# Other slots for twelve projection units beside the dilated and memory attention

**Trace summary.** One profiled execution on the slowest core, in us unless ns is written; L12 is line 12 of the kernel. 1 busy time (PEld: TensorE's weight loads), 2 busy tenths in 40 slices (PEclk: granted clock), 3 DMA queues, 4 the chain that ended last, 5 costly groups with the idle time before them and its releaser, 6 DMA issues.

```text
span 617.9 us, 12108 instructions
## 1 busy us (share of the span) xinstructions
PE 600.6 (97%) x4945; PEld 556.9 (90%) x4945; DVE 315.1 (51%) x654; ACT 280.4 (45%) x573; POOL 97.2 (16%) x182
## 2 busy tenths in 40 slices
PE   7999999999999999999979999999999999999996
PEld 5999999888999999999968887789999999998774
DVE  3862213696514884575425656457645445235342
ACT  4964444576446423434444546455622422322142
POOL 2000100000013224556552422100000000010000
PEclk8899999999999999999979999999999999999999
DMA  8426443220235765777454534123442442251012
GB/s 302 148 73 236 140 150 124 69 69 2 69 112 193 245 201 181 229 230 242 150 172 135 163 103 153 46 70 103 124 134 85 137 132 74 69 195 48 0 37 102
DMA packets 58442, 81.02 MB, mean 131 GB/s; under 512 B 4602, under 2 KB 48178, under 8 KB 58131
## 3 DMA queue, kind: packets, MB, share of 16 engines
q1 hardware_dynamic: 49538, 54.54, 27.3%
q0 software_dynamic: 8848, 25.71, 13.3%
HBM read 72.99 MB, written 7.24 MB: 130 GB/s over the span
## 4 chain that ended last, share of the span: by engine, by line
PE 86%; DVE 4%; ACT 4%; DMA 3%; issue 1%; SPq 0%; POOL 0%; ACTq 0%; POOLq 0%
PE pj L773 19%; PE pj L774 19%; PE pj L775 18%; PE pt_bank L883 3%; PE ps L773 2%; PE po_bank L926 2%; PE ps L774 2%; PE ps L775 2%; PE ps L784 2%; PE ps L865 2%; DMA out<-stage 2%; PE po_bank L909 1%; DVE w_lo L1531 1%; PE ps L1148 1%; PE ps L1149 1%
## 5 line engine op out<-in xcount | busy, mean ns | idle before, releaser
L773 PE MATMUL pj<-xh,w_hi 128*128 128x260 f32 x1024 | 294.9, 288 | 0.1
L774 PE MATMUL pj<-xh,w_lo 128*128 128x260 f32 x1024 | 289.9, 283 | 0.0
L775 PE MATMUL pj<-xl,w_hi 128*128 128x260 f32 x1024 | 289.7, 283 | 0.0
L773 PEld LDWEIGHTS pj<-xh,w_hi 128*128 128x128 f32 x1024 | 193.6, 189 | 5.4 <-issue 3.8
L774 PEld LDWEIGHTS pj<-xh,w_lo 128*128 128x128 f32 x1024 | 193.6, 189 | 0.2
L775 PEld LDWEIGHTS pj<-xl,w_hi 128*128 128x128 f32 x1024 | 193.6, 189 | 0.0
L1531 DVE TENSOR_TENSOR w_lo<-w_raw,w_hi 128x1024 fp32r<-128x1024 f32 x76 | 90.4, 1221 | 138.4 <-ACT w_hi L1182 138.4
L1182 ACT ACTIVATE w_hi<-w_raw 128x1024 fp32r<-128x1024 f32 x76 | 76.9, 1049 | 0.0
L1253 ACT ACTIVATE gate<-pj 128x260 f32<-128x260 f32 x44 | 17.0, 387 | 69.1 <-PE pj L775 69.1
L1310 ACT ACTIVATE work<-pt_bank 128x512 f32<-128x512 f32 (+3 forms) x40 | 21.2, 531 | 19.3 <-PE pt_bank L883 18.5
L1253 ACT ACTIVATE region<-pj 128x260 f32<-128x260 f32 x28 | 10.8, 385 | 42.3 <-PE pj L775 42.3
(11 more groups left out here) (355 smaller groups left out, 964.9 us busy)
## 6 DMA issues: line engine op xcount, KB each, us to landing
w_raw<-in_w_in SPq DMA_DIRECT2D x64, 512.0 KB, 4.0
ring<-in_cache_diff_kv POOLq DMA_DIRECT2D x24, 256.0 KB, 3.5
out<-stage SPq DMA_DIRECT2D x19, 256.0 KB
w_raw<-in_w_out SPq DMA_DIRECT2D x8, 512.0 KB, 4.6
ring<-in_cache_mem_kv POOLq DMA_DIRECT2D x12, 256.0 KB, 3.7
w_raw<-in_w_mem_kv SPq DMA_DIRECT2D x4, 512.0 KB, 7.0
region<-in_x_prompt SPq DMA_DIRECT2D x4, 512.0 KB, 9.3
q_all<-q_rows POOLq DMA_DIRECT2D x8, 256.0 KB, 3.6
```

The costliest lines, as they stand in the source:

```text
L773: pe.matmul(out, wh, mh, start=(i == 0), stop=False)
L774: pe.matmul(out, wl, mh, start=False, stop=False)
L775: last = pe.matmul(out, wh, ml, start=False, stop=(i == n - 1))
```

**Starting point.**

| | before |
|---|---|
| median of 3 runs (lowest, highest) | 616.09 us (615.51, 617.85) |
| span of the profiled execution | 617.9 us |
| TensorE busy | 600.6 us (97%) |
| VectorE busy | 315.1 us (51%) |
| ScalarE busy | 280.4 us (45%) |
| share of TensorE in the chain that ended last | 86% |
| stage BM in the trace | about 315.7 to 407.4 us |
| one projection unit on TensorE at full clock | 333.86 to 336.83, 2.97 us |

**Task.**

```python
h = rms_norm(x, g_norm) @ w_in
qa, ka, va, za, qkv_b, zb, qm, zm, gates = jnp.split(h, IN_SPLIT_POINTS, axis=-1)
...
# B: three dilated groups, 4 heads, merged by softmax denominators
groups = [dilated_group(qb[g], kb[g], vb[g], q_pos, win, dil, slopes_b)
          for g, (win, dil) in enumerate(DILATED_GROUPS)]
# M: cross-attention into 256 memory tokens, 4 heads
o_m = memory_attend(qm, mem_kv)
...
g = jax.nn.sigmoid(gates).reshape(b, t, N_BRANCH, D_MODEL)
mixed = g[:, :, 0] * p_a + g[:, :, 1] * p_b + g[:, :, 2] * p_m
return x + mixed @ w_out
```

**Modification.** The list of steps that take a projection unit in stage BM is another. The order of the units, and all other instructions, are the same; the steps of the weight splits follow from the list.

```diff
-        SLOTS = {"A": [0, 1, 2, 4, 6, 8, 10, 12, 14, 16, 17, 18], "BM": [1, 3, 5, 7, 9, 11, 13, 15, 17, 20, 22, 24]}
+        SLOTS = {"A": [0, 1, 2, 4, 6, 8, 10, 12, 14, 16, 17, 18], "BM": [1, 4, 7, 10, 13, 16, 17, 19, 20, 22, 23, 25]}
         LAST_SLOT = {"A": OA_UNITS + 3, "BM": OB_UNITS + OM_UNITS + 2}
         FILL, SPLIT, SPLIT_LO = {}, {}, {}
         for which, n0 in (("A", N_A), ("BM", N_BM)):
             FILL[which] = {s: (n0 + i // 4, i % 4) for i, s in enumerate(SLOTS[which])}
             ...
             for s, (n, k) in FILL[which].items():
                 if k == 3:
                     for half in range(2):
                         SPLIT[which].setdefault(s + half, []).append((n + 2, half))
                         SPLIT_LO[which].setdefault(min(s + half + 1, LAST_SLOT[which]), []).append((n + 2, half))
```

**After the run.** The edit cost 1.1% of the run time.

The changed kernel took 623.89 us (median of 5 runs, 619.71 to 625.93), the kernel before 616.09 us (median of 5, 615.51 to 617.85). The ratio is 1.0113, with a 95% interval of 1.0081 to 1.0145: the change makes the kernel slower, by 5.0 to 8.9 us.

The account below looks back on a forecast made before the run. TensorE was taken to set the stage's time. Terms 1.2 + 1.4 + 0.5 + 1.0 - 0.2 gave 3.9 us, taken as 3.4: likeliest 619.5 us, 8 in 10 between 616.8 and 621.7.

Parts of the forecast that it names:

- Step 3 loses its unit: Dilated part: step 3 keeps only its sample visit, next scores wait for the maximum until near 329.4; some 1.2 us open.
- Steps 5 and 11 left with transposes alone: Dilated part: two transpose sets share one bank, the second waits for ScalarE's copy of the first; 0.7 us each time.
- 0.5 for a copy behind a weight split: Around step 11 in the dilated part: a high split sits ahead of a copy as well; 0.5 us.
- The end, 1.0 us: Stage end: both low halves fall into step 26 ahead of two copies, so sample outputs come late; 1.0 us.
- The two older waits at the end: Stage end: two 0.69 us waits stay, since the last values still follow directly on the copy of their own transposes.
- 0.2 us gained in the memory part: Memory part: beyond the two end waits, about 0.2 us of TensorE gaps can be filled, a gain.
- The sum of 3.9 us cut to 3.4: Whole stage: terms sum to 3.9 us; some may hide in neighbouring steps, so 3.4 us is taken.
- The strongest way to the other side: Gaps at steps 3, 5, 11 close, later units cover one end wait: 615.6 us; within 0.5% had chance 0.39.

**Why the prediction was wrong.**

The prediction was 619.5 us, 616.8 to 621.7, with slower as the likeliest outcome. The measured 623.89 us is slower and above the range. The mechanism, waits that open on TensorE, was right. What failed is the sum of them: it was put at 3.4 us, and the trace shows 5.3.

**The main cause.** TensorE is the bound engine of this attention stage and its work is the same; the change opens waits in it. In two traces that enter the stage alike, one of the kernel before and one of the changed kernel run again, the stage takes 100.10 us instead of 94.76: 5.34 us more. In the set of runs of that second trace the changed kernel took 622.89 us (10 runs) and the kernel before 616.44 (31 runs), slower by 3.2 to 6.8 us, so the 5.34 us lie within the interval. By steps, each projection unit taken at 2.93 us: step 3 left without its unit 1.28, steps 4 and 5 1.24, steps 10 and 11 1.01, steps 12 and 13 0.22, the memory part 0.41, the end of the stage 1.01, the entry 0.18; the pairs 6-7, 8-9 and 14-15 nothing.

**Step 3 loses its unit, 1.2 us.** Right: 1.28. VectorE's weight split (1.22 us) delays the maximum that the next scores need, ScalarE's copy the transposes ahead of them, and nothing is left on TensorE to cover them: 0.86 us of wait stand before the transposes and 0.28 before the scores. Moving that one unit alone cost 1.8 us in the trace, part of it knocked on into steps 4 and 5.

**Steps 5 and 11 left with transposes alone, 0.7 us each, and 0.5 for a copy behind a weight split.** Right in kind and too small; together 1.9 us were forecast, and 2.47 came (1.24 + 1.01 + 0.22). The wait itself is 0.78 us, but the two sets of transposes start 1.38 us apart, where the scores followed such a set after 0.53 us before the change, and values nearby wait too (0.18 us). With the units of steps 4 and 10 put one step later, to 5 and 11, these three pairs took 6.43, 6.21 and 7.21 us instead of 7.45, 7.22 and 7.43; that kernel took 620.31 us beside 615.91 before, against 622.89 beside 616.44.

**The end, 1.0 us.** Right: both weight splits now fall into the last step, 2.36 us ahead of two copies that the sample outputs wait for; 1.01 us. Moving the last unit alone showed 1.04 us. The two older waits at the end stay, as forecast: 1.4 us before and after.

**0.2 us gained in the memory part.** Wrong in sign: it loses 0.41. Step 15 lost its unit too, so the values of the pair of steps 12 and 13 come right behind short scores (0.70 us) while the copy that they need still stands behind an exponential on ScalarE; TensorE waits 0.43 us. The same wait stands in all five traces without a unit in step 15 and in none of the three with one.

**The sum of 3.9 us cut to 3.4, because neighbours might hide some.** The traces show nothing hidden. TensorE has no slack in this stage, so a wait opened in it is not made good in the next step: with the unit of step 3 moved alone, the pairs behind it repeat to about 0.01 us, and no later pair makes up for an earlier one. Of the 1.9 us between 3.4 and 5.3, the memory part makes 0.6, the steps left with transposes 0.6, this cut 0.5, and the entry, which no term covered, 0.2. With the sizes above the forecast would have been 621.4 us.

**The range** would have held 621.4 us; both medians of the changed kernel, 623.89 and 622.89 us, lie above it. What is left beyond the waits, about 1 us between the medians of 622.89 and 616.44 us and 2.5 us between those of 623.89 and 616.09 us, no trace shows; both intervals (3.2 to 6.8 and 5.0 to 8.9 us) hold the 5.3 us of the waits. Where the kernel ran again it is not a matter of the clock: the mean granted clock averages 0.989 over the runs of either kernel, and their times average 622.4 and 616.6 us, 5.8 us apart. In the first comparison, of 623.89 with 616.09 us, the clock is a candidate: the mean clock of the five changed runs averages 0.987, the fastest at 0.993 (619.71 us) and the slowest at 0.981 (625.93 us), but of the runs of before beside them only the traced one has its clock on record (0.986). A low stretch behind the end of the stage, worth 1.5 us, was traced in two of the five traces of kernels whose last unit stands in step 25, and in none of the three with it in step 24; neither trace of the changed kernel is among those two. So for the changed kernel a cost of the clock is argued and not shown, and it stays open.

**The strongest way to the other side**, that VectorE and ScalarE run ahead far enough to close the gaps and the later units cover an end wait, fell. In this kernel they can't run ahead: the maximum needs the scores, the scores the bank of the maximum before, and the transposes the one bank that ScalarE copies; the gaps at steps 3, 5 and 11 are in both traces of the change.

Nor does a lower number of units in the dilated part cost this by itself. With six units in steps 0 to 15 (1, 3, 5, 7, 11, 13; the change has five there, the kernel before eight) and six behind them (17, 18, 20, 21, 22, 24) the kernel took 618.56 us against 615.91, 2.7 us more (interval 1.2 to 4.2); its trace shows 1.4 us of waits, 0.75 of them from a weight split that came into a pair without a unit.

**What to carry to other kernels.**

When filler work stands between short dependent steps, count for each step what covers each hand-over (the bank's copy, the maximum, the weight split), not the average: here two units taken out of steps 9 and 15, which keep a visit, cost nothing in those pairs and 0.4 us one step on, while two that stood a single step too early (4 and 10 instead of 5 and 11) cost 2.25 us in the trace. On a saturated engine add up such waits in full. Moving filler also moves all that is timed by it; look up where the splits land before judging the slots.

**What the runs showed of the hardware.**

The granted clock falls to the lower level (0.50 of full, 1.2 of 2.4 GHz) where this stage begins, behind a wait of 0.7 to 3.3 us and one of 0.7 to 1.0 us close together, in seven of the eight traces. In the eighth (the changed kernel with its units of steps 4 and 7 back in 3 and 5) it stayed at 1.00 behind waits of 0.84 and 0.99 us, although 0.68 and 0.98 us were enough in two others, and steps 0 and 1 took 6.54 us instead of 8.07 to 9.62. The same holds at the end of the stage: waits of 0.69, 0.69 and 0.93 us were followed by a low stretch in two traces and by none in three. So such waits do not always bring the clock down, and executions of one program differ: ten of the changed kernel went from 618.45 us at a mean clock of 0.993 to 624.84 us at 0.987, with 624.45 us at 0.984. The Trainium skill says, in "TensorE: Matmul & The Clock Gate", section "What's actually happening", that the throttled state is the default and activity releases it. The traces agree as far as they go: behind the end of the stage the clock came back to 1.00 while units were running, after 1.5 us had been lost (208.9 instead of 207.4 us from the sample outputs to the end of the execution).
